# Two of the six modulation columns ahead of the projection, the others inside it

## What was changed

The modulation stage loads only the first 2048 columns of w_mod (shift and scale of norm 1), in eight parts of 128 rows, all issued at once into buffers of their own. For each part four products of 512 columns go to four groups of 32 output partitions; the stationary operand is 32 columns wide (two vectors and 30 columns of zeros). The result is copied, transposed four times on TensorE, and added to the bias columns, without a way through DRAM. The w_in loads are issued behind those of w_mod, the small loads from ScalarE's queue. The other 4096 columns move into the projection: each of its eight latent tiles loads 1024 x 512 of w_mod into one buffer, multiplies it in 32 products of 128 columns (four groups of output partitions, eight steps of 128 rows), and ScalarE copies, VectorE adds the bias and the queue stores the row. The scale of norm 2, which nothing read, is no longer computed.

```diff
@@ -89,64 +89,34 @@
...
-    NCH = 12
+    WIDE = 2 * D
...
-        (crow, ccol, cexp, csilu), _ = m.run(m.R1 + 2 * 16384, [
-            ("crow", [16, P], F32), ("ccol", [P, 16], F32), ("cexp", [P, 16], F32), ("csilu", [P, 16], F32)])
-        wch = [m.at(f"wmod{i}", [P, KD, 512], F32, m.R1 + 16384 * i) for i in range(2)]
-        (bch0, bch1, row0, row1, vrows), _ = m.run(m.R1 + 2 * 16384 + 1024, [
-            ("bch0", [2, 512], F32), ("bch1", [2, 512], F32), ("mrow0", [2, 512], F32), ("mrow1", [2, 512], F32),
-            ("vrows", [N_COLS, P], F32)])
-        bch, row = (bch0, bch1), (row0, row1)
-        wsrc = a["w_mod"].rearrange("l (k p) n -> p (l k) n", p=P)
+        s_col, s_silu = sem("c_cols_kept"), sem("silu_ready")
+        s_w = [sem(f"wmod_in{k}") for k in range(KD)]
+        s_mm, s_kept, s_t = sem("mod_rows_done"), sem("mod_rows_kept"), sem("mod_rows_transposed")
+        s_v, s_vt, s_ld = sem("vec_rows_in"), sem("vec_rows_transposed"), sem("loads_done")
+        wch = [m.at(f"wmod{k}", [P, WIDE], F32, SB0 + 4608 + 8192 * k) for k in range(KD)]
+        (crow, ccol, cexp, vrows, mrows), _ = m.run(m.R1, [
+            ("crow", [16, P], F32), ("ccol", [P, 16], F32), ("cexp", [P, 16], F32), ("vrows", [N_COLS, P], F32),
+            ("mrows", [P, 512], F32)])
+        wsrc = a["w_mod"].rearrange("l (k p) n -> (l k) p n", p=P)
+        w_in_src = a["w_in"].rearrange("l (k p) n -> (l k) p n", p=P)
...
-                def load(j, i):
-                    sp.dma_start(wch[i][:, :, :], wsrc[:, :, bass.ds(j * 512, 512)]).then_inc(s_w[i], 16)
-                    sp.dma_start(bch[i][0:1, :], a["b_mod"][:, bass.ds(j * 512, 512)]).then_inc(s_b[i], 16)
-                    sp.dma_start(bch[i][1:2, :], a["b_mod"][:, bass.ds(j * 512, 512)]).then_inc(s_b[i], 16)
...
-                def refill(h, i):
-                    sp.wait_ge(s_row, 2 * h + i - 1)
-                    load(2 * h + i, i)
...
-                sp.dma_start(m.bgates[:, :], a["b_gates"].to_broadcast([P, 16])).then_inc(s_ld, 16)
-                sp.dma_start(m.cs_tab[:, :, :], a["cs_tab"].rearrange("(t p) n -> p t n", p=P)).then_inc(s_ld, 16)
-                sp.dma_start(m.sn_tab[:, :, :], a["sn_tab"].rearrange("(t p) n -> p t n", p=P)).then_inc(s_ld, 16)
-                sp.wait_ge(s_row, NCH)
-                sp.wait_ge(s_st0, 8 * NCH)
-                sp.wait_ge(s_st1, 8 * NCH)
-                md = a["mod"]
-                sp.dma_start(vrows[0:48, :], md[0:1, :].rearrange("a (r p) -> (a r) p", p=P)).then_inc(s_v, 16)
-                sp.dma_start(vrows[48:64, :], md[1:2, 0:2 * D].rearrange("a (r p) -> (a r) p", p=P)).then_inc(s_v, 16)
-                for name, r in (("norm1_g", R_N1), ("norm2_g", R_N2), ("q_norm_g", R_QN), ("kv_norm_g", R_KVN), ("m_norm_g", R_MN)):
-                    src = a[name].rearrange("l (r p) -> (l r) p", p=P)
-                    sp.dma_start(vrows[r:r + src.shape[0], :], src).then_inc(s_v, 16)
+                for k in range(KD):
+                    sp.dma_start(wch[k][:, :], wsrc[k][:, 0:WIDE]).then_inc(s_w[k], 16)
+                for k in range(KD):
+                    sp.dma_start(m.w_in[:, k, :], w_in_src[k]).then_inc(s_ld, 16)
                 sp.wait_ge(s_ld, 16 * (KD + 3))
...
+                pool.memset(m.csilu[:, :, :], 0.0)
...
-                dve.tensor_tensor(csilu[:, :], ccol[:, :], cexp[:, :], ALU.mult).then_inc(s_silu, 1)
-                def finish(j, i, first):
-                    dve.wait_ge(s_mm, j + 1)
-                    dve.wait_ge(s_b[i], 32 * (j // 2 + 1) if first else 32 * j2 + 32)
-                    if not first:
...
+                dve.wait_ge(s_id, 2)
+                dve.tensor_tensor(m.csilu[:, :, 0:2], ccol.rearrange("p (a k) -> p k a", a=2),
+                                  cexp.rearrange("p (a k) -> p k a", a=2), ALU.mult).then_inc(s_silu, 1)
                 dve.wait_ge(s_vt, 1)
                 chain.done(dve.tensor_copy(m.cols[:, :], PS[:, 3, 0:N_COLS]))
-                for dst, g, sc in ((m.s1x, R_N1, R_SC1), (m.s1c, R_N1, R_CSC1), (m.s2, R_N2, R_SC2)):
+                dve.wait_ge(s_mm, 1)
+                dve.tensor_copy(mrows[:, :], PS[:, 0, :]).then_inc(s_kept, 1)
+                dve.wait_ge(s_t, 1)
+                got = PS[:, 1, :].rearrange("p (q g n) -> p g q n", q=4, g=4)
+                for x in range(2):
+                    cols = m.cols[:, 16 * x:16 * x + 16].rearrange("p (g q) -> p g q", g=4)
+                    chain.done(dve.tensor_tensor(cols, got[:, :, :, x], cols, ALU.add))
+                for dst, sc in ((m.s1x, R_SC1), (m.s1c, R_CSC1)):
                     chain.done(dve.scalar_tensor_tensor(out=dst[:, :], in0=m.cols[:, sc:sc + KD], scalar=1.0,
-                                                        in1=m.cols[:, g:g + KD], op0=ALU.add, op1=ALU.mult))
+                                                        in1=m.cols[:, R_N1:R_N1 + KD], op0=ALU.add, op1=ALU.mult))
...
-                def chunk(j, i, first):
-                    pe.wait_ge(s_w[i], 16 if first else 16 * j2 + 16)
-                    if not first:
-                        pe.wait_ge(s_row, j - 1)
-                    for k in range(KD):
-                        mm = pe.matmul(PS[0:2, i, :], csilu[:, k:16:KD], wch[i][:, k, :], start=(k == 0), stop=(k == KD - 1))
-                    mm.then_inc(s_mm, 1)
-                for i in range(2):
-                    chunk(i, i, True)
-                with pe.Fori(1, NCH // 2) as j2:
-                    for i in range(2):
-                        chunk(2 * j2 + i, i, False)
-                pe.wait_ge(s_v, 7 * 16)
+                pe.wait_ge(s_v, 6 * 16)
                 pe.transpose(PS[:, 3, 0:N_COLS], vrows[:, :], m.ident[0:N_COLS, 0:N_COLS]).then_inc(s_vt, 1)
+                pe.wait_ge(s_silu, 1)
+                for k in range(KD):
+                    pe.wait_ge(s_w[k], 16)
+                    for g in range(4):
+                        mm = pe.matmul(PS[32 * g:32 * g + 32, 0, :], m.csilu[:, k, :], wch[k][:, 512 * g:512 * g + 512],
+                                       start=(k == 0), stop=(k == KD - 1))
+                mm.then_inc(s_mm, 1)
+                pe.wait_ge(s_kept, 1)
+                for q in range(4):
+                    tr = pe.transpose(PS[:, 1, q * P:(q + 1) * P], mrows[:, q * P:(q + 1) * P], m.ident[:, :])
+                tr.then_inc(s_t, 1)
...
+                bsrc = a["b_mod"][:, 0:WIDE].rearrange("l (r p) -> (l r) p", p=P)
+                for x in range(2):
+                    act.dma_start(vrows[16 * x:16 * x + 16, :], bsrc).then_inc(s_v, 16)
+                for name, r in (("norm1_g", R_N1), ("q_norm_g", R_QN), ("kv_norm_g", R_KVN), ("m_norm_g", R_MN)):
+                    src = a[name].rearrange("l (r p) -> (l r) p", p=P)
+                    act.dma_start(vrows[r:r + src.shape[0], :], src).then_inc(s_v, 16)
+                act.dma_start(m.bgates[:, :], a["b_gates"].to_broadcast([P, 16])).then_inc(s_ld, 16)
+                act.dma_start(m.cs_tab[:, :, :], a["cs_tab"].rearrange("(t p) n -> p t n", p=P)).then_inc(s_ld, 16)
...
-                def store(j, i):
-                    act.wait_ge(s_row, j + 1)
-                    act.dma_start(a["mod"][:, bass.ds(j * 512, 512)], row[i][:, :]).then_inc(s_st[i], 16)
...
@@ -236,12 +198,23 @@
...
+        (x0, x1, xn, hx0, hx1, cqn, ckvn, krn, krt, junk, st, bm), end = m.run(m.R1, [
             ("x0", [P, D], F32), ("x1", [P, D], F32), ("xn", [P, D], F32), ("hx0", [P, KD, P], F32),
             ("hx1", [P, KD, P], F32), ("cqn", [P, QL], F32), ("ckvn", [P, KVL], F32), ("krn", [P, ROPE], F32),
-            ("krt", [P, ROPE], F32), ("junk", [P, D], F32), ("stats", [P, 16], F32)])
+            ("krt", [P, ROPE], F32), ("junk", [P, D], F32), ("stats", [P, 16], F32),
+            ("later_bmod", [P, TX, P], F32)])
+        assert end <= m.R1 + 32768
         xt, hx = (x0, x1), (hx0, hx1)
+        (wm, mraw, mrow0, mrow1), end = m.run(m.R1 + 32768 + 4 * KEYS, [
+            ("later_wmod", [P, KD, 512], F32), ("later_raw", [P, P], F32),
+            ("later_row0", [P, P], F32), ("later_row1", [P, P], F32)])
+        mrow = (mrow0, mrow1)
+        assert end <= 229344
+        wm_src = a["w_mod"].rearrange("l (k p) n -> p (l k) n", p=P)
         T = PS[:, 6:8, :].rearrange("p b n -> p (b n)")
         xsrc = a["x"].rearrange("b (t p) d -> (b t) p d", p=P)
         csrc = a["ctx"].rearrange("b (t p) d -> (b t) p d", p=P)
...
@@ -262,16 +235,43 @@
             return min(kind + 1, 2)
         with nc.Block() as block:
+            @block.gpsimd
+            def _(pool):
+                pool.memset(bm[:, :, :], 0.0).then_inc(s_bz, 1)
             @block.sync
             def _(sp):
+                def store(u, j):
+                    sp.wait_ge(s_mr, u + 2)
+                    sp.dma_start(a["mod"][0:1, bass.ds(u * 512 + M_G1, 512)].rearrange("a (g n) -> (a g) n", g=4),
+                                 mrow[j][0:P:32, :]).then_inc(s_ms[j], 16)
```

(130 more changed lines are left out.)

1 line of the change is left out of this document (removed).

## The program it belongs to

```python
mod_x = (silu(c) @ w_mod + b_mod)[:, None, :]            # w_mod is 1024 x 6144
mod_c = (silu(c_ctx) @ w_mod + b_mod)[None, None, :]
sh1, sc1, g1, sh2, sc2, g2 = jnp.split(mod_x, 6, axis=-1)
csh1, csc1, *_ = jnp.split(mod_c, 6, axis=-1)            # the others are not used at this depth
hx = rms_norm(x, norm1_g) * (1 + sc1) + sh1
hc = rms_norm(ctx, norm1_g) * (1 + csc1) + csh1
mix_x = token_mixer(hx, hc, w_in, ...)   # px = hx @ w_in, pc = hc @ w_in (1024 x 2224); attention, mLSTM, w_out
x = x + g1 * mix_x
x = x + g2 * routed_ffn(rms_norm(x, norm2_g) * (1 + sc2) + sh2, ...)   # 32 experts, top 4
return rms_norm(x, final_norm_g)
```

## Baseline

| what | us |
| --- | --- |
| measured, median of three runs | 3089.35 (3085.34 to 3089.95) |
| the profiled execution, its own time from first to last instruction (the span of the trace) | 3095.7 |
| TensorE busy, whole span | 2844.2 (92%) |
| TensorE busy from 20 to 40 us and from 80 to 100 us (modulation) | 17.89 and 16.55 of 20.00 |
| TensorE busy from 120 to 140 us (seam of the two stages) | 10.52 of 20.00, granted clock 0.63 |
| TensorE busy from 180 to 220, 220 to 260 and 340 to 380 us (projection) | 40.00 of 40.00 each, granted clock 1.00 |
| DMA traffic from 40 to 80 us, and from 180 to 260 us | 392 to 398 GB/s, and 14 GB/s |

### Profiler output for the unedited kernel

One profiled execution on the slowest core, in us unless ns is written; L12 is line 12 of the kernel. 1 busy time (PEld: TensorE's weight loads), 2 busy tenths in 40 slices (PEclk: granted clock), 3 DMA queues, 4 the chain that ended last, 5 costly groups with the idle time before them and its releaser, 6 DMA issues. The chain is left out here.

```text
span 3095.7 us, 37801 instructions
## 1 busy us (share of the span) xinstructions
PE 2844.2 (92%) x12240; PEld 2030.3 (66%) x12240; DVE 2219.7 (72%) x2322; ACT 1547.4 (50%) x1486; POOL 269.1 (9%) x212
## 2 busy tenths in 40 slices
PE   7799949879999889399999999999999999999993
PEld 1366638635555444387888888888888888888882
DVE  0111154635444377698999999999999999999995
ACT  0122211223323211176777777777777777777774
POOL 0000000000000000012111111111111111111110
PEclk9899977989999889699999999999999999999997
DMA  8400000100000211556618669997666966679993
GB/s 329 149 20 20 0 0 0 63 13 3 6 3 1 72 68 68 199 177 196 196 27 300 217 216 378 371 321 276 216 240 203 366 211 214 218 265 328 377 353 134
DMA packets 257975, 527.36 MB, mean 170 GB/s; under 512 B 26617, under 2 KB 26850, under 8 KB 256818
## 3 DMA queue, kind: packets, MB, share of 16 engines
q1 hardware_dynamic: 243922, 475.97, 42.8%
q0 software_dynamic: 13968, 50.86, 6.9%
q10 hardware_dynamic: 48, 0.05, 0.0%
HBM read 487.98 MB, written 38.85 MB: 170 GB/s over the span
## 5 line engine op out<-in xcount | busy, mean ns | idle before, releaser
L1855 DVE TENSOR_TENSOR wl<-w,wh 128x2048 fp32r<-128x2048 f32 x580 | 1301.6, 2285 | 26.8 <-ACT wh L1803 20.9
L1803 ACT ACTIVATE wh<-w 128x2048 fp32r<-128x2048 f32 x580 | 1111.0, 1916 | 291.4 <-PE PS L1717 290.6
L1717 PE MATMUL PS<-wh,xTh 128*128 128x512 f32 x1536 | 497.5, 405 | 5.5 <-DVE wl L1855 5.5
L1717 PE MATMUL PS<-wl,xTh 128*128 128x512 f32 x1536 | 474.9, 390 | 0.0
L1717 PE MATMUL PS<-wh,xTl 128*128 128x512 f32 x1536 | 474.3, 390 | 0.0
L1717 PEld LDWEIGHTS PS<-wh,xTh 128*128 128x128 f32 x1536 | 285.8, 189 | 70.0 <-DVE wl L1855 6.6
L1717 PEld LDWEIGHTS PS<-wl,xTh 128*128 128x128 f32 x1536 | 288.5, 188 | 61.8
L1717 PEld LDWEIGHTS PS<-wh,xTl 128*128 128x128 f32 x1536 | 288.6, 188 | 61.7
L1717 PE MATMUL PS<-wh,hTh 128*128 128x512 f32 x768 | 261.5, 421 | 1.6 <-DVE hTl L1848 1.6
L423 PE MATMUL PS<-w_in,hx 128*128 128x512 f32 (+5 forms) x768 | 249.3, 482 | 1.6 <-ACT hx L298 1.6
L1717 PE MATMUL PS<-wh,hTl 128*128 128x512 f32 x768 | 241.0, 395 | 0.0
(11 more groups left out here) (325 smaller groups left out, 2900.1 us busy)
## 6 DMA issues: line engine op xcount, KB each, us to landing
w<-in_w_gu_dram SPq DMA_DIRECT2D x512, 512.0 KB, 9.4
w<-in_w_down_dram SPq DMA_DIRECT2D x256, 512.0 KB, 9.3
wmod<-in_w_mod_dram SPq DMA_DIRECT2D x12, 2048.0 KB, 9.4
w_in<-in_w_in_dram SPq DMA_DIRECT2D x8, 1112.0 KB, 10.4
x<-in_x_dram SPq DMA_DIRECT2D x8, 512.0 KB, 3.3
w_out<-in_w_out_dram SPq DMA_DIRECT2D x1, 4096.0 KB, 14.6
ox<-in_x_dram SPq DMA_DIRECT2D x8, 512.0 KB, 3.8
acc_dram<-x SPq DMA_DIRECT2D x8, 512.0 KB, 2.6
```

Source lines behind the costliest of these rows:

```text
L1717: mm = pe.matmul(PS[:, bank + g, :], op[:, k, :], ws[slot][:, kk, g, :], start=False, stop=(last and op is xs[1]))
L1803: act.activation(wh[c % SLOTS][:, :], w[c][:, :], ACT.Copy).then_inc(s_hi, 1)
L1855: dve.tensor_tensor(wl[c % SLOTS][:, :], w[c % NW][:, :], wh[c % SLOTS][:, :].bitcast(F32), ALU.subtract).then_inc(s_lo, 1)
```

## Forecast, written ahead of the run

It took modulation to be bound by its loads at about 390 GB/s and the projection by a gapless TensorE: 3089 - 72 + 28 = 3045 us, raised to 3048 us for possible lack of overlap, range 3028 to 3080.

## On the chip

The kernel now needs 1.8% less time.

The changed kernel takes 3034.79 us (median of 4 runs, 3029.76 to 3035.90) against 3088.48 us before (4 runs, 3085.34 to 3089.95): ratio 0.9818, 95% interval 0.9806 to 0.9829, so 53.7 us faster.

A forecast was written before the change was run, and what follows sets the result against it.

The forecast's parts named there:

- The modulation stage: Before the projection: 17.5 MB loaded in 45 us after 4 us of start, ending near 50 us, about 72 us less.
- The start of the projection: From the request for context tiles to the first product of the projection: stays at 9.4 us.
- The loads and copies in the projection: Per latent tile, the 2048 KB load, bias addition and two copies hide within some 33 us, adding nothing.
- The later products: In the projection on TensorE: 512 added records, partly overlapping, at about 0.055 us each, adding 28 us.
- The sum: Whole kernel: 3089 - 72 + 28 = 3045 us, raised to 3048 us for the chance of no overlap.
- The strongest way to the other side: In the projection: no overlap and weight loads costing as much again, 77 us, about 3096 us; chance of slower 0.03.

## Afterwards

### Why the prediction was right, and the one term that was off

**What set the outcome.** The kernel became 53.7 us faster (3088.48 to 3034.79 us) because the projection begins at 48.67 us instead of 122.43, and pays only 16.8 us for what it took over. Two thirds of w_mod, eight of twelve chunks, are now loaded under the projection, whose TensorE is busy throughout and whose DMA queues were almost idle (14 GB/s); only their products are paid there. The modulation stage has 17.5 MB to load instead of 34.3 MB.

The changed stage ends with its bytes: a run with 7.34 MB more of unread loads in it ended it 17.6 us later, at 417 GB/s. The stage before did not. Its loads waited for buffers still in use (283 GB/s from 80 to 108 us), its last bytes had landed by 109.5 us, and 13 us of products, store and read back followed. So moved bytes alone do not account for the 73.8 us. A run that kept the old form (two buffers, rows stored to DRAM and read back) for the columns that stay began the projection at 59.28 us. From there, moving the eight chunks out of the old form is worth 63.2 us and the new form another 10.6. The 16.8 MB of the eight chunks are 40.2 us at 417 GB/s (an estimate), so some 23 of the 63.2 us are waits that the old form had around them. The new form with all twelve chunks was not run; how much of the gain it would give without moving anything is not shown.

**The modulation stage: right, in part by luck.** The prediction had 17.5 MB in 45 us behind 4 us of start, an end near 50 us and 72 us saved; the trace has 48.67 and 73.8. Two small misses cancel in it. It took 390 GB/s from the trace before, while the undisturbed stream ran at about 415, which is 42.2 us for 17.5 MB; and the start, a dip at 7.5 to 10.5 us and the 0.8 us behind the last byte come to 6.5 us instead of 4. For the stage before, it had 88 us of loads and 82 us of products; the 34 us that are left of the 122.4 it put on shared buffers and the tail, without a size, which did no harm because it read the end of that stage from the trace. The Trainium skill ("DMA: Bandwidth & Descriptors", Specifications) gives 435 GB/s as the ceiling of the fabric and about 358 GB/s as the limit of a core at the memory; the slices at 404 to 433 GB/s and the 417 GB/s of the added loads lie above the second and just under the first. The prediction had the products and the new transposition hidden under the loads, and they were, with the scales ready at 29.75 us.

**The start of the projection: right.** It was to stay at 9.4 us from request to first product, and took 9.31. TensorE had rested longer ahead of it, from 28.9 to 54.4 us, but both kernels reach their first product at half clock (granted 0.50, which is 1.2 of 2.4 GHz) and come back to full clock soon after it: 3.5 us in the changed kernel (57.98 to 61.5 us), 2.9 us before (131.86 to 134.8). The gaps between the starts of records of 288 columns change there from 480 to 243 ns in both. That is 0.6 us more of half clock.

**The loads and copies in the projection: right.** The 2048 KB load of a tile, the bias addition and the two copies were to hide behind some 33 us of a tile. TensorE was never idle ahead of one of the products moved there (the later products), and the projection is only 1.2 us longer than the added busy time explains.

**The later products: the term that was mis-sized.** A product is two records of TensorE, so the later products are 512 records. The prediction left open whether four products that write four different column groups (32 output partitions each) run together, took a partial overlap bound by weight loads at 0.055 us a record, 28 us, and added 3 us for the chance of none. They overlap nearly fully: four records start within 20 ns of each other, the next four 110 ns after, and 512 records take 15.6 us, 0.030 us each. No price of weight loads on top showed: these overlap as the products do, 13.5 us busy for 512. A set of four records of 512 columns took 0.43 us at full clock in the modulation stage, about four times the 0.110 us of 128 columns, so the price goes with the columns. The overlap is a matter of order alone: with the same products done one column group at a time they took 47.6 us and the kernel 3067.04 us; with all of them done twice in the interleaved order, busy time rose by 14.0 us and the projection by 15.2. Inside one group a record follows the last by 109 ns, 56 us for 512 (an estimate), near the 60 us that the prediction had for no overlap; it came to 47.6 because even that order runs two groups together at each change of group. The Trainium skill ("TensorE: Matmul & The Clock Gate", Part 3: Packing small matmuls) puts matmuls with starts about 4 ns apart when each has its own column group, and gives 2.38 times the speed for three groups of 32 columns with 512 columns of data; the four groups here start 6 to 7 ns apart, and are 47.6 / 15.6 = 3.05 times as fast as the order that keeps to one group. The same part says that weight loads overlap running matmuls only in another row group. Here all use the same rows, and by the records the weight loads of a set start 6 to 8 ns apart, while the matmul of the set's first group, begun 2 ns after its own weight load, is under way; as far as these records tell, the measurement goes against the rule for column groups.

**The sum.** 3048 us were predicted, with 3028 to 3080 as the range; 3034.79 was measured. The terms read from the trace give -73.8 + 16.8 = -57.0 us, the medians -53.7. What makes up the 3.3 us stays open: from the projection's end to attention the traces of kernels with the same code there take 176.8 to 182.7 us, and from attention to the end 2486.1 to 2493.2, more than that difference. The strongest way to the other side, products that do not overlap and weight loads that double their price (77 us, 3096 us), did not occur; even one group at a time they cost 47.6 us.

### What to carry to other kernels

Ask of a stage that only feeds the next which of its loads the next one needs at its start, and move the others under a stage whose DMA queues are idle; check the price in the engine that is full there, since that alone is paid. Where an operand has few columns, put the results of consecutive products into different column groups, with the group as the innermost loop: the order, not the amount of work, made the difference between 15.6 and 47.6 us. Then look at what runs behind the last load. In the stage before, 13 us of products, store and read back did, so a shorter tail should have ended it sooner by itself (argued from the trace, not run). In the changed stage the scales are ready 19 us before the stage ends with its last load, so faster products would not end it sooner.

### What the runs showed that was not expected

- Column groups overlap for float32 products of only 128 columns, weight loads included: one set of four in 110 ns, the pitch of a single record of the same length (109 ns in one group; 111 to 112 for records of full width). At a granted clock of one half the sets of four with 512 columns in the modulation stage started 0.85 us apart, at full clock 0.43.
- Two chains of eight products each in their own column group run together in part even when they are issued one behind the other (gaps of 6, 103, 30, 79, 30, 79 ns at the change).
- The span from the projection's end to attention, where the code is the same in all kernels, differs by up to 6 us between their traces (176.8 to 182.7). VectorE is as busy in it, TensorE longer: from 368.84 to 541.48 us of the changed kernel the view of windows has

```profile
368.84:541.48 172.64, 126.23 (x916) 113.09 (x916) 114.53 (x323) 29.25 (x86) 0.54 (x2) 0.81 0.00 0
```

(columns: length, busy us and count of TensorE, its weight loads, VectorE, ScalarE, GpSimd, granted clock, DMA share, GB/s), and the same stretch before lasts 176.89 us with TensorE busy for 130.49 us at a granted clock of 0.79 and VectorE for 114.55. No run here tells what decides it, so the 4.3 us are not put down to the change.
